# A two-layer decoder trunk on one core: attention values in column halves, three modulation parts on VectorE, and another order of the first loads

**Profile.** How to read it: one execution, slowest core, us unless ns; L and a number is a source line. 1 busy time by engine, 2 the same in 40 slices (tenths; PEclk the granted TensorE clock), 3 DMA queues, 4 the chain that set the end, 5 groups by cost and what they waited for, 6 DMA issues and landing times.

```text
span 1039.0 us, 20424 instructions
## 1 busy us (share of the span) xinstructions
PE 986.8 (95%) x7817; PEld 917.9 (88%) x7817; DVE 741.0 (71%) x1113; ACT 525.2 (51%) x735; POOL 18.0 (2%) x23
## 2 busy tenths in 40 slices
PE   3699999999999999999999999999999999999997
PEld 2498899889888999989898999888998989999997
DVE  2448889986485787876345698999558577888733
ACT  2655355547444555653345544654734465555532
POOL 5000000000000000000000000000000000000001
PEclk9899999999999999999999999999999999999999
DMA  9865545546594555966763545553678635555551
GB/s 306 293 203 166 174 149 187 173 139 233 203 353 153 161 164 176 350 244 238 275 203 93 161 138 172 187 165 132 204 243 310 216 124 163 177 188 163 185 181 42
DMA packets 138952, 202.25 MB, mean 195 GB/s; under 512 B 3416, under 2 KB 114148, under 8 KB 138852
## 3 DMA queue, kind: packets, MB, share of 16 engines
q1 hardware_dynamic: 138501, 200.68, 57.6%
q10 hardware_dynamic: 351, 0.21, 0.1%
HBM read 199.83 MB, written 1.05 MB: 193 GB/s over the span
## 4 chain that ended last, share of the span: by engine, by line
PE 73%; DVE 13%; issue 7%; ACT 2%; DMA 2%; SPq 2%; DVEq 0%; ACTq 0%
PE PB L1282 16%; PE PB L1284 15%; PE PB L1283 15%; DVE wL L866 5%; DVE buf L953 2%; PE SC L1282 2%; PE MI L1233 2%; PE SC L1283 2%; PE SC L1284 2%; DMA raw<-in_w_in 2%; DVE rdev L1011 1%; PE PB L1305 1%; PE ST L1335 1%; DVE cb L1099 1%; PE TR L1284 1%
## 5 line engine op out<-in xcount | busy, mean ns | idle before, releaser
L866 DVE TENSOR_TENSOR wL<-raw,wH 128x2048 fp32r<-128x2048 f32 (+3 forms) x152 | 322.8, 2125 | 120.1 <-ACT wH L610 118.5
L1282 PE MATMUL PB<-hH,wH 128*128 128x256 f32 x1376 | 398.0, 289 | 7.6 <-DVE wL L866 7.5
L1284 PE MATMUL PB<-hH,wL 128*128 128x256 f32 x1376 | 390.6, 284 | 0.0
L1283 PE MATMUL PB<-hL,wH 128*128 128x256 f32 x1376 | 390.5, 284 | 0.0
L610 ACT ACTIVATE wH<-raw 128x2048 fp32r<-128x2048 f32 (+3 forms) x152 | 268.3, 1782 | 123.9 <-DMA raw<-in_w_down 57.4
L1282 PEld LDWEIGHTS PB<-hH,wH 128*128 128x128 f32 x1376 | 265.1, 193 | 22.7 <-issue 12.3
L1283 PEld LDWEIGHTS PB<-hL,wH 128*128 128x128 f32 x1376 | 265.2, 193 | 0.9 <-issue 0.7
L1284 PEld LDWEIGHTS PB<-hH,wL 128*128 128x128 f32 x1376 | 265.1, 193 | 0.0
L953 DVE SCALAR_TENSOR_TENSOR buf<-G,vec,buf 128x256 f32<-128x256 f32 x240 | 98.0, 477 | 0.3
L1305 PE MATMUL PB<-hH,wH 128*128 128x256 f32 x192 | 56.9, 297 | 15.2 <-DVE hL L883 12.3
L1099 DVE SCALAR_TENSOR_TENSOR cb<-PB,vec,cb 128x255 f32<-128x255 f32 (+1 forms) x88 | 36.3, 476 | 32.2 <-ACT cb L757 32.2
(11 more groups left out here) (257 smaller groups left out, 1695.6 us busy)
## 6 DMA issues: line engine op xcount, KB each, us to landing
raw<-in_w_in SPq DMA_DIRECT2D x48, 1024.0 KB, 5.4
raw<-in_w_up SPq DMA_DIRECT2D x44, 1024.0 KB, 5.1
ada<-in_ada_w SPq DMA_DIRECT2D x40, 1024.0 KB, 7.6
raw<-in_w_down SPq DMA_DIRECT2D x22, 1024.0 KB, 4.9
ada_pre<-in_ada_w SPq DMA_DIRECT2D x8, 1024.0 KB, 11.8
raw<-in_w_o SPq DMA_DIRECT2D x8, 1024.0 KB, 8.3
raw<-in_w_out_diff SPq DMA_DIRECT2D x4, 1024.0 KB, 5.0
raw<-in_w_out_conv SPq DMA_DIRECT2D x4, 1024.0 KB, 7.4
```

The source lines that it names most:

```text
L866: dve.tensor_tensor(wL[s][:, 0:size], raw[s][:, 0:size], wH[s][:, 0:size].bitcast(F32), ALU.subtract).then_inc(w_lo[s], 1)
L1282: pe.matmul(out, a, xh(k), start=first and k == 0, stop=False, skip_group_check=True)
L1283: pe.matmul(out, a, xl(k), start=False, stop=False, skip_group_check=True)
L1284: ins = pe.matmul(out, b, xh(k), start=False, stop=last and k == kt - 1, skip_group_check=True)
```

**Starting point.**

- time, median of 3 runs: 1041.09 us (1040.82 to 1041.31)
- the profiled execution: 1040.82 us
- its span: 1039.0 us
- TensorE busy: 986.8 us (95%)
- VectorE busy: 741.0 us (71%)
- ScalarE busy: 525.2 us (51%)
- GpSimd busy: 18.0 us (2%)
- moved by DMA: 202.25 MB, mean 195 GB/s

**Reference program.**

```python
c_act = jax.nn.silu(c)
for l in range(DEPTH):
    mod = (c_act @ ada_w[l] + ada_b[l])[:, None, :]          # 1024 x 6144 per layer
    sh1, sc1, gt1, sh2, sc2, gt2 = jnp.split(mod, N_MOD, axis=-1)
    h = rms_norm(x, norm1_g[l]) * (1.0 + sc1) + sh1
    x = x + gt1 * token_mixer(h, ...)
    h = rms_norm(x, norm2_g[l]) * (1.0 + sc2) + sh2
    x = x + gt2 * conv_gated_mlp(h, ...)
return rms_norm(x, final_g)

# in token_mixer, 8 MLA heads of 64 value columns, causal softmax over 256 positions
out = jnp.einsum('bgts,bgsd->bgtd', w, v)
```

**Change tried.**

1. **Values.** The two uses of an MLA pair become one. Four matmuls of 64 value columns each write the two halves of the partitions of `OB` (`tile_position` 0 and 64), head by head with its own weights, `PT[0]` and a second tile `PT[1]` that lies in `xn`. One eviction of 128 partitions on ScalarE and one on VectorE take the place of two of 64 each. It stands where use B stood.
2. **Modulation.** For layer 1 the parts 0, 1 and 3 leave TensorE's products. VectorE multiplies each chunk by its column of `c_col` and adds it up (`ada_sums`, two operations over 128x1024 per chunk, into `ups`), in layer 0's w_down chunks 66 to 73. `reduce_sums` adds over the partitions, 8 matmuls with `ones`, after chunks 69, 72 and 74. Part 2 of layer 1 stays in the pause; its four chunks are now issued after chunk 1 of layer 1.
3. **First loads.** The queue of SyncE has chunk 0's weights between the first four and the last four chunks of `ada_pre`, and no vectors in between: eight loads of vectors go to ScalarE's queue. Part 1 of layer 0 gets banks of its own (`SC[0]`, result in `TR`). ScalarE and VectorE do `high(0, 0)`, `low(0, 0)`, the flush of vectors and the reciprocal ahead of its end; `high` of chunk 1 moves behind the shifts. GpSimd's angle steps use `xn` as a spare tile.
4. **Border.** `norm` is split in `invert` and `scaled`. In layer 0 the flush of layer 1's vectors and `invert` stand ahead of the jump back, `scale_now` and `scaled` behind it.

```diff
-OB_USES = ["V0", "PD0", "V1", "PD1", "PD2", "PD3", "PM0A", "PM0B", "PM1A", "PM1B", "PM2A", "PM2B", "PM3A", "PM3B"]
+OB_USES = ["V0", "PD0", "V1", "PD1", "PD2", "PD3", "PM0", "PM1", "PM2", "PM3"]
...
-VALUES_AT = {9: "PD0", 11: "PD1", 14: "PD2", 16: "PD3", 19: "PM0A", 21: "PM0B", 24: "PM1A", 26: "PM1B",
-             29: "PM2A", 31: "PM2B", 34: "PM3A", 35: "PM3B"}
+VALUES_AT = {9: "PD0", 11: "PD1", 14: "PD2", 16: "PD3", 21: "PM0", 26: "PM1", 31: "PM2", 35: "PM3"}
...
-ADA_PARTS = [2, 3, 4, 5, 0, 1]
-ADA_GAP, ADA_NEXT, ADA_CHUNKS = 12, 16, 24
-ADA_STEPS = [1, 4, 7, 10, 14, 18, 23, 27, 31, 33, 35, 37] + [None] * 4 + [61, 62, 63, 64, 67, 68, 69, 71]
-ADA_LOADS = [n + 1 for n in ADA_STEPS[:ADA_GAP]] + [39, 40, 42, 41] + [59, 60, 61, 62, 65, 66, 67, 69] + [71, 72, 73, 75]
-ADA_BUF = [0] * ADA_GAP + [1, 2, 3, 0] * 4
-ADA_REDUCE_AT = {12: 0, 29: 1, 39: 2, UP + 4 * UP_LOOPS: 3, 65: 4, 73: 5}
+ADA_PARTS = [2, 3, 4, 5]
+ADA_ONCE, ADA_GAP, ADA_CHUNKS = 8, 12, 16
+ADA_STEPS = [1, 4, 7, 10, 14, 18, 23, 27, 31, 33, 35, 37] + [None] * 4
+ADA_LOADS = [n + 1 for n in ADA_STEPS[:ADA_GAP]] + [39, 40, 42, 41]
+ADA_BUF = [0] * ADA_GAP + [1, 2, 3, 0] * 2
+ADA_REDUCE_AT = {12: 0, 29: 1, 39: 2, UP + 4 * UP_LOOPS: 3}
...
+SUM_PARTS = [0, 1, 3]
+SUM_STEPS = [66, 67, 67, 68, 69, 70, 70, 71, 72, 73, 73, 73]
+SUM_LOADS = [59, 60, 61, 62, 70, 71, 71, 72, 73, 74, 74, 75]
+SUM_BUF = [1, 2, 3, 0] * 3
+SUM_REDUCE_AT = {69: 0, 72: 1, 74: 2}
...
+            load_first(0)
             sp.dma_start(pos_i[:, :], positions.broadcast_to([P, T])).then_inc(s_pos, 16)
+            load_first(1)
             sp.dma_start(mask[:, :], consts[:, C_MASK:NC_CONST]).then_inc(s_mask, 16)
             sp.dma_start(lam_in[:, :, :, :].rearrange("p l a b -> p (l a b)"),
                          diff_lambda.rearrange("(o l) a b -> o (l a b)", o=1).broadcast_to([P, LAYERS * 4 * HD])).then_inc(s_lam, 16)
-            for a in range(ADA_FIRST):
-                load_vectors(sp, vectors[1 + 4 * a:5 + 4 * a] if a in (1, 2) else [])
-                part, i = divmod(a, ADA_PART)
-                sp.dma_start(ada_pre[:, a, :, :],
-                             ada_v[:, 2 * i:2 * i + 2, 1024 * part:1024 * (part + 1)]).then_inc(ada_pre_in[a], 16)
+            load_first(2)
+            load_first(3)
+            load(0, 0)
+            for a in range(ADA_PART, ADA_FIRST):
+                load_first(a)
...
+            def load_sum(b):
+
+                part, i = SUM_PARTS[b // ADA_PART], b % ADA_PART
+                if b < ADA_PART:
+                    sp.wait_ge(ada_used, ADA_FIRST + ADA_GAP + b + 1)
+                else:
+                    sp.wait_ge(ada_sum, 2 * (b - 3))
+                at = SUM_BUF[b]
+                sp.dma_start(ada[at][:, :, :],
+                             ada_v[:, (LAYERS - 1) * DT + 2 * i:(LAYERS - 1) * DT + 2 * i + 2,
+                                   1024 * part:1024 * (part + 1)]).then_inc(ada_in[at], 16)
...
+                if n in SUM_LOADS:
+                    with sp.If(l < LAYERS - 1):
+                        for b in range(len(SUM_LOADS)):
+                            if SUM_LOADS[b] == n:
+                                load_sum(b)
+                if n == 1:
+                    with sp.If(l > 0):
+                        for i in range(ADA_PART):
+                            load_ada(LAYERS - 2, ADA_CHUNKS + i)
...
+                with sp.If(l < LAYERS - 1):
+                    load(l + 1, 0, layer=LAYERS - 1)
...
+            load_vectors(act, vectors[5:])
...
-                        p, r0 = int(use[2]), 0 if use[3] == "A" else 64
-                        act.activation(oAH[r0:r0 + 64, p, :], OB[r0:r0 + 64, 0:T], ACT.Copy).then_inc(o_hi, 1)
+                        act.activation(oAH[:, int(use[2]), :], OB[:, 0:T], ACT.Copy).then_inc(o_hi, 1)
...
+            squares(0, 0)
+            act.wait_ge(s_ones, 1)
             ada_evict(ADA_PART)
+            high(0, 0)
+            for l in range(LAYERS):
+                evict_vectors(l)
+            act.wait_ge(s_lame, 1)
+            act.activation(lam_s[:, :, :], lam_s[:, :, :], ACT.Exp).then_inc(s_lamx, 1)
+            act.wait_ge(s_ang, 1)
+            act.wait_ge(s_ones, 1)
+            act.activation(turns[:, :, :], ang[:, :, :], ACT.Abs).then_inc(s_abs, 1)
+            act.activation(sin[:, 0, :], ang[:, 0, :], ACT.Sin)
+            act.activation(turnM[96:128, :], ang[96:128, 1, :], ACT.Sin)
+            act.wait_ge(s_abs, 1)
+            act.activation(cos[:, 0, :], turns[:, 0, :], ACT.Sin, bias=half_pi[:, :], scale=-1.0)
+            act.activation(turnM[0:96, :], turns[0:96, 1, :], ACT.Sin, bias=half_pi[0:96, :],
+                           scale=-1.0).then_inc(s_table, 1)
             root(0, 0)
-            ada_evict(2 * ADA_PART)
-            high(0, 0)
-            high(0, 1)
+            ada_evict(2 * ADA_PART, SC[0])
+            tanh_again(0, 0)
             with act.Fori(0, LAYERS) as l:
                 shifted(l, 0)
+                with act.If(l < 1):
+                    high(l, 1)
...
+            def ada_sums(l, n):
+
+                steps = [b for b in range(len(SUM_STEPS)) if SUM_STEPS[b] == n]
+                ends = [j for at, j in SUM_REDUCE_AT.items() if at + 1 == n]
+                if not steps + ends:
+                    return
+                with dve.If(l < LAYERS - 1):
+                    for j in ends:
+                        dve.wait_ge(mi_full, 7 + j)
+                        dve.tensor_tensor(mod[:, SUM_PARTS[j] * DT:(SUM_PARTS[j] + 1) * DT], MI[:, 0:2 * DT:2],
+                                          vec_all[:, LAYERS - 1, V_ADAB + SUM_PARTS[j] * DT:V_ADAB + (SUM_PARTS[j] + 1) * DT],
+                                          ALU.add).then_inc(mi_read, 1)
+                    for b in steps:
+                        part, i = divmod(b, ADA_PART)
+                        acc = sums[part % 2]
+                        dve.wait_ge(ada_in[SUM_BUF[b]], 16 * sum_loads(b))
+                        for k in range(2):
+                            w, c = ada[SUM_BUF[b]][:, k, :], c_col[:, 2 * i + k, 0:1]
+                            if i + k == 0:
+                                if part == 2:
+                                    dve.wait_ge(mi_full, 7)
+                                ins = dve.tensor_scalar(acc, w, c, None, ALU.mult)
+                            else:
+                                dve.wait_ge(ada_sum, 2 * b + k)
+                                ins = dve.scalar_tensor_tensor(acc, w, c, acc, ALU.mult, ALU.add)
+                            ins.then_inc(ada_sum, 1)
...
+            low(0, 0)
+            dve.wait_ge(s_vt, 1 + LAYERS)
+            ada_end(0, 1, vec_all[:, 0, :])
+            dve.wait_ge(s_lamx, 1)
+            link(dve.tensor_tensor(lamb[:, 0, :], lam_s[:, :, 1], lam_s[:, :, 0], ALU.subtract))
+            link(dve.tensor_tensor(lamb[:, 1, :], lamb[:, 0, :], vec_all[:, :, V_LAM], ALU.subtract))
+            flush_vectors(0)
             dve.wait_ge(s_table, 1)
-            low(0, 0)
-            ada_end(1, 2, vec_all[:, 0, :])
+            invert(0, 0)
+            ada_end(1, 2, vec_all[:, 0, :], TR)
             before_loop = chain.n
             chain.n = 0
             with dve.Fori(0, LAYERS) as l:
                 chain.base = l * V_LINKS + before_loop
-                flush_vectors(l)
-                norm(l, 0)
+                scale_now(l)
+                scaled(l, 0)
...
+                    flush_vectors(LAYERS - 1)
+                    invert(l + 1, 0)
...
+            def reduce_sums(j):
+
+                after(mi_read, 6 + j)
+                after(ada_sum, 2 * ADA_PART * (j + 1))
+                for m in range(DT):
+                    ins = pe.matmul(MI[:, 2 * m:2 * m + 2], sums[j % 2][:, m * P:(m + 1) * P], ones[:, 0:2], start=True,
+                                    stop=True, skip_group_check=True)
+                ins.then_inc(mi_full, 1)
...
+                turn_vectors(l)
+            after(x_ready, DT)
+            for i in range(ADA_PART):
+                after(ada_pre_in[ADA_PART + i], 16)
+                ada_products(ada_pre[:, ADA_PART + i, :, :], i, SC[0])
+            reduce_ada(2, TR)
...
-                        v = [vM[int(use[2]) % 2][:, t, :] for t in range(2)]
-                    pe.matmul(OB[:, 0:T], v[0], PT[:, 0:T], start=True, stop=False, skip_group_check=True)
-                    pe.matmul(OB[:, P:T], v[1], PT[:, T:T + P], start=False, stop=True,
-                              skip_group_check=True).then_inc(ob_full, 1)
+                        for t, (t0, at) in enumerate(((0, slice(0, T)), (P, slice(T, T + P)))):
+                            for m in range(2):
+                                r = slice(64 * m, 64 * m + 64)
+                                ins = pe.matmul(OB[r, t0:T], vM[int(use[2]) % 2][:, t, r], PT[m][:, at], start=(t == 0),
+                                                stop=(t == 1), tile_position=(0, 64 * m), skip_group_check=True)
```

(1 more changed line is left out.)

188 lines of the change are left out of this document (98 added, 90 removed).

**Forecast.** TensorE (95% busy) bounds layer 0's w_down, VectorE a stretch of layer 1, transfers the start. Terms -5.3 - 2.1 - 2.0 + 0 + 0.7 - 1.2 = -9.9 us against 1040.82 gave 1031 us, range 1025 to 1035.5.

**After the run.** Faster: a run takes 1.0% less time than it did.

The changed kernel takes 1031.39 us (median of 4 runs, 1029.67 to 1031.75), the kernel before 1041.2 (1040.82 to 1041.51); the ratio is 0.990, with an interval of 0.989 to 0.992. Forecast were 1031.0 us and a range of 1025.0 to 1035.5. The profiled execution took 1031.64 us. The time is right, but of the six terms only three are; the others are off by -1.1, -4.0 and +2.7 us, and a seventh thing, which no term held, costs 2.7 us more in the profiled execution. These errors nearly cancel, so that the total came out so close is luck. This part shows where the time went; the runs behind it show why.

The account below looks back on a forecast made before the run.

Parts of the forecast that it names:

- End of layer 0: Layer 0's w_down stretch: modulation products and two reductions leave TensorE, three new reductions and 0.5 us waits come: -5.3 us.
- Sums on VectorE: Layer 0's w_down: 24 operations of 1.25 us, 30 us in all, fit on VectorE; cost nothing, bounds 0 to 4 us.
- Part 3 behind VectorE's stretch: Layer 1: chunk 27's products and the reduction at 29 leave TensorE, -2.1 us; the other three chunks give nothing.
- Values in halves: MLA pairs of both layers: products side by side at 0.90 us per pair instead of 1.30; -2.0 us in all.
- Pairs 2 and 3 give 0.4 each: Last two MLA pairs of each layer: each saves 0.4 us, 0.8 us per layer.
- The border: Between layer 0 and layer 1: inversion ahead of the jump leaves less of the edge hidden; +0.7 us, bounds 0.2 and 1.2.
- the edge thus takes up to 3.75 us: Loop's edge on VectorE between the layers: up to 3.75 us, of which 2.28 were hidden before the change.
- The start: Kernel start: `xn` 3.4 us earlier, 1.2 given back by chunk 1 and 1.0 by the clock; -1.2 us.
- Everything passes: Rival, whole kernel: all 12 chunks and the halves count in full, border nothing; -18.8, 1022 us; chance 0.12.
- not side by side: Rival, MLA values: halves don't run side by side, a pair costs 1.55 us; 1035 us; chance 0.08.
- held up: Rival, end of layer 0: VectorE's sums hold TensorE up, kernel slower; 1049 us at 2.2 us each; chance 0.06.
- a start without gain: Rival, kernel start: half clock and chunk 1 eat the gain, +1 in place of -1.2; 1033 us; chance 0.08.

Follow-up runs that it names:

- run 4: Changed kernel with part 3 of the modulation back on TensorE in both layers, products at chunks 14, 18, 23 and 27: 1029.79 us.
- run 7: Changed kernel with useless products added on TensorE behind chunks 14, 18 and 23 of layer 1: 1029.99 us.
- run 8: Kernel before with only the MLA values in column halves and their evictions changed: 1036.37 us.
- run 9: Kernel before with VectorE's subtraction for the last pair's first half moved behind the two gate evictions at step 34: 1039.4 us.
- run 2: Changed kernel with VectorE's copies of the vectors and the inversion of layer 1 behind the loop's jump again: 1029.72 us.
- run 3: Changed kernel with the whole first norm of layer 1 ahead of the loop's jump, and layer 0's ahead of the loop: 1027.62 us.
- run 5: Run 4 with the four loads of layer 1's part 2 issued at chunks 72 to 75 of layer 0: 1026.84 us.
- run 6: Changed kernel with the edits of runs 3, 4 and 5 together: 1024.83 us.
- run 1: Changed kernel measured again, unedited: 1031.27 us.
- run 10: Changed kernel with useless products added on TensorE in the start, behind part 1's four groups and its reduction: 1031.89 us.
- run 11: Run 6 plus the useless products of run 10 and ScalarE's copy of chunk 1's weights ahead of layer 0's first shifts: 1022.71 us.

**Why the prediction was right in time, and where it was not.**

**End of layer 0: right.** Forecast -5.3, measured -5.2 us (chunk 59 to 75). The two marks that I named are there, 224 passes from `ada` and 48 from `ups` (from the lists of these tiles):

```profile
L1343 PE MATMUL MI<-ada,c_col x224: 592/592/617, 57.4 to 823.7; 128*32 128x512 f32 x112
```

```profile
L1353 PE MATMUL MI<-ones,ups x48: 170/251/251, 490.8 to 524.7; 128*128 128x2 f32 x48
```

The term that no row had shown, the new reduction, lasts 1.71 us more than a bare chunk (7.47 against 5.76), forecast 1.85:

```profile
490.65 0.28 PE L1406 MATMUL OB<-gH,wL 128*128 128x256 f32 x1
490.77 1.85 PE L1353 MATMUL MI<-ones,ups 128*128 128x2 f32 x16
492.48 0.36 PE L1404 MATMUL SC<-gH,wH 128*128 128x256 f32 x1
```

**Sums on VectorE: right.** Forecast nothing. A sum lasts 1.28 us, and 1.31 to 1.39 from start to start (forecast 1.25), the first of a part 0.75, VectorE is busy 45.9 of 55 us, and TensorE has no wait there (window of the stretch, against 21.3 of 60 in the earlier trace rows):

```profile
481.00:536.00 55.00, 55.00 (x455) 53.11 (x458) 45.90 (x44) 19.57 (x18) 0.00 (x0) 1.00 0.96 364
```

```profile
470.23 0.75 DVE L1177 TENSOR_SCALAR ups<-ada,c_col 128x1024 f32<-128x1024 f32 x1
471.01 1.28 DVE L1180 SCALAR_TENSOR_TENSOR ups<-ada,c_col,ups 128x1024 f32<-128x1024 f32 x1
472.22 2.28 DVE L932 TENSOR_TENSOR wL<-raw,wH 128x2048 fp32r<-128x2048 f32 x1
```

**Part 3 behind VectorE's stretch: right.** Chunk 27 gives 1.08 and the reduction at 29 gives 0.89 us (1.54 less 0.65 for the values), forecast 2.1 in all. That the other three chunks give nothing held too: with the clock up (runs 4 and 7) the stretch from 14 to 27 is 0.6 us shorter than before, which is what the values' relief gives. The sign named for it failed: the wait for `wL` ahead of chunk 26 of layer 1 was to grow from 1.92 to about 5 us and is 2.16. The freed time went into three waits (1.25, 2.25 and 2.16 us) and into products at half clock.

**Values in halves: the mechanism right, the term mis-sized by 4.0 us.** Forecast -2.0, measured -6.0 (2.97 in layer 0, and as much in layer 1, where with the clock up in run 7 chunks 13 to 36 give 5.01, 1.97 of it part 3's; 5.9 in run 8). A pair is as cheap as I took it:

```profile
185.85 0.43 PE L1484 MATMUL OB<-PT,vM 128*64 128x256 f32 x1
...
186.65 0.71 PE L1518 MATMUL SC<-kM,qD 128*128 128x128 f32 x4
```

0.80 us from start to start, 0.99 with what it adds to the neighbouring chunks, forecast 0.90. The halves do run side by side: both heads' products start at the same time. What failed is the sentence "Pairs 2 and 3 give 0.4 each". Chunk 34 alone gives 2.08 us. There stood the first half of pair 3; 0.65 is its products, and run 9 shows 1.43 for the wait of the gate evictions behind its subtraction, together 2.08. I had summed the engines' own times and not asked what stood behind the waiting subtraction in VectorE's order. The other pairs came near the forecast: +0.22 and -0.31 us for +0.2 and -0.4, and VectorE's relief 0.79 for 0.42.

**The border: the term mis-sized by 2.7 us.** Forecast +0.7 (0.2 to 1.2), measured +3.4. The step that failed is "the edge thus takes up to 3.75 us", carried over as if fixed. Runs 2 to 6 show two causes: the inversion's wait for ScalarE's root holds VectorE's sequencer, so the jump starts 4.1 us later (worth 0.6 to 0.8 us here, run 2); and the four loads of part 2, which the change put behind chunk 1 of layer 1 on SyncE's queue, keep the DMA engines full while all three engines fetch, at 5.0 to 6.6 us a jump (before: 2.9 to 4.1). This is the larger one: moving them gives 3.2 us up to the start of chunk 0 (run 5). That all transfers share the same DMA engines stood in my own account of the start, from the Trainium skill, DMA: Bandwidth & Descriptors; its section Issuing engines are not separate DMA queues says it again. I used it for the loads and not for the fetches; the jumps at a share of 0.3 and of 1.0 agree with it, and so do the packets of the fetches behind run 5. "Their loads are later, but land before the sums of squares are done" looked at the user of the loads and not at who else needs the DMA engines. Behind the longer pause (5.0 us for `hL`) chunk 0 of layer 1 also ran at half clock, 7.91 us against 7.42 before and 6.21 in run 5.

**Layer 1's clock: a step that was missing.** Forecast for layer 1 was -3.1 us (part 3 and the values), measured -2.35, although the values gave 2 us more there than forecast. "Nothing" for the three chunks inside VectorE's stretch was right for work and wrong for the clock: work taken off an engine that waits anyway left longer pauses, half clock came with them, and that cost 2.7 us in this execution (81.31 against 78.60 in run 7), 1.3 in that of run 1 and next to nothing in run 3's. The prediction looked for half clock at the start alone.

**The start: better than the term, by luck.** Forecast -1.2, measured -2.25. `xn` starts at 41.34 (forecast 41.6), and then 1.4 us are given back in chunk 0. A sign that I had named as one against me did come: half clock over more than 10 us at the start, 13.7 us from 15.0 besides the 10.2 from 38.9. No loss from the first of these is seen, since TensorE still waits 1.57 us for the last `ada_pre` behind it. I had added 1.2 for chunk 1's late weights and 1.0 for the clock. Runs 10 and 11 show that they lie under each other: taking the half clock away gives nothing, taking both gives 1.3 us (chunk 0 takes 6.96 us, 8.24 in run 6); the weights alone weren't tried. Here two delays that end at the same place didn't add.

The rivals fell. "Everything passes" (1022) is refuted by the stretch from 14 to 27, "not side by side" by the pair's 0.80 us, "held up" by the w_down window, and "a start without gain" by the start's -2.25. What none of them held is that this program has 8.7 us more in it (run 11).

**What to carry to other kernels.**

Ask of every operation that waits what stands behind it in its engine's order; a cheap eviction that waited 5 us cost what stood behind it, and to move it cost nothing here. At a loop's edge count the jump of every engine, look at what holds each sequencer ahead of it, and keep bulk loads off the DMA engines there. Before work is taken off an engine that waits anyway, look at its granted clock: if its pauses grow, taking it off can cost time, and by a different amount in each execution.

**What the runs showed of the hardware that I had not expected.**

- A jump back over a large loop body took 2.5 to 3.1 us on VectorE and ScalarE and 3.5 to 4.0 on TensorE with the DMA engines mostly idle, and 5.0 to 6.6 on all three with them full. The list of waits names another operand in its place (run 3) or "issue". The Trainium skill, Advanced Engine Details and Errata, section Control Flow Timing, gives a compare-and-branch about 108 ns; by it the border would lose nothing to jumps. The traces don't bear that out for this jump, and their numbers decide. The same page, section ISA Cache, gives two lines of 256 instructions (more on TensorE); from that I take it that a loop body longer than that is fetched anew at its edge. The trace agrees: the instruction packet that TensorE waits for starts 1.0 to 4.0 us behind its branch back (table behind run 5), and fetches are transfers of their own on the page of the changed kernel (packets, MB, share):

```profile
q8 instruction: 65, 1.06, 0.4%
```

They are 16 KB each.
- A wait of the inversion for a semaphore held back the jump behind it: reached at 534.9 in the changed kernel and 530.8 in run 2, the same program but for that.
- TensorE's granted clock fell to half at or just behind pauses of 1.3 to 2.3 us in a stretch that VectorE bounds, not in every execution, and 3.6 us of useless products kept it up at two of three places (run 7). At half clock a product of 128x256 took 0.21 us, at full 0.12.
- Two executions of one kernel differed by 1.4 us in one chunk, by the length of one half-clock stretch alone (run 1).

Open: whether the values' missing 1.1 us in the median of run 8, and of run 9 (1.8 in place of 2.9), is the start's spread alone. How many of the half-clock stretches a given execution has is open too. A run that leaves the jump alone and only adds loads wasn't made.
